# A hybrid attention, state-space and expert layer on eight cores: expert rows change DMA engine by two ranks, and the last v tiles by a second exchange

**Profiler page.** One profiled execution on the slowest core, in us unless ns is written; L12 is line 12 of the kernel. 1 busy time (PEld: TensorE's weight loads), 2 busy tenths in 40 slices (PEclk: granted clock), 3 DMA queues, 4 the chain that ended last, 5 costly groups with the idle time before them and its releaser, 6 DMA issues.

```text
span 430.6 us, 8989 instructions; the slowest of 8 cores (424.0 to 430.6 us)
## 1 busy us (share of the span) xinstructions
PE 369.1 (86%) x3852; PEld 251.3 (58%) x3852; DVE 162.8 (38%) x399; ACT 107.4 (25%) x217; POOL 70.5 (16%) x83
## 2 busy tenths in 40 slices
PE   6999999999998999855666670887989999999993
PEld 5777777778557668710223240776876666767630
DVE  3738453225342133010300750794723344333311
ACT  2213004000253010000001122456653343433310
POOL 0003000000000000000100165223224444444000
PEclk9899999999999999966665796699899999999999
DMA  8999999999999999999999999999999999999991
GB/s 196 321 343 348 359 342 336 346 342 341 347 349 343 323 331 355 337 346 342 341 344 347 347 317 339 345 320 337 343 336 341 333 337 334 317 335 343 340 352 75
DMA packets 16526, 141.75 MB, mean 329 GB/s; under 512 B 3153, under 2 KB 3699, under 8 KB 4343
## 3 DMA queue, kind: packets, MB, share of 16 engines
q1 hardware_dynamic: 6718, 82.23, 55.9%
q0 software_dynamic: 9472, 57.80, 39.5%
q10 hardware_dynamic: 296, 1.14, 0.9%
HBM read 150.21 MB, written 0.26 MB: 349 GB/s over the span
## 4 chain that ended last, share of the span: by engine, by line
PE 55%; DMA 29%; DVE 7%; ACT 3%; issue 2%; another core or an unknown queue 2%; SPq 1%; DVEq 0%; POOLq 0%; ACTq 0%
DMA ring<-in_weights 21%; PE ps L660 15%; PE ps L998 11%; DMA ring<-in_v_tab,swapped 6%; PE ps L1010 6%; PE ps L647 5%; PE ps L1083 4%; DMA ring<-in_u_tab,eidx 2%; PE ps L879 2%; PE ps L1019 1%; PE ps L804 1%; PE ps L794 1%; DVE first L1493 1%; PE ps L684 1%
## 5 line engine op out<-in xcount | busy, mean ns | idle before, releaser
L660 PE MATMUL ps<-xg,ring 128*128 128x256 f32 x320 | 73.7, 389 | 3.9 <-DMA ring<-in_weights 3.4
L660 PEld LDWEIGHTS ps<-xg,ring 128*128 128x128 f32 x320 | 61.0, 193 | 16.4 <-DMA ring<-in_weights 4.0
L998 PEld LDWEIGHTS ps<-consts,ring 128*128 128x128 f32 x480 | 54.8, 147 | 25.0 <-issue 16.7
L998 PE MATMUL ps<-consts,ring 128*128 128x128 f32 x480 | 63.7, 286 | 5.9 <-ACT conv L588 3.4
L647 PE MATMUL ps<-ring,uq 128*32 128x256 f32 x256 | 23.8, 523 | 10.7 <-DMA ring<-in_weights 9.5
L588 ACT ACTIVATE vx<-ps 128x512 f32<-128x512 f32 x44 | 24.9, 600 | 27.4 <-PE ps L998 25.5
L443 POOL DMA_INDIRECT ring<-in_u_tab,wanted x26 | 25.7, 989 | 36.6 <-PE ps L998 18.2
L1083 PE MATMUL ps<-ring,vx 128*32 128x512 f32 x224 | 29.6, 603 | 2.0 <-DMA ring<-in_v_tab,swapped 2.0
L1555 DVE COPY conv<-ps 128x512 f32<-128x512 f32 x22 | 15.2, 692 | 35.3 <-PE ps L998 33.8
L422 POOL IOTA rs_row<- 128x128 f32 x1 | 0.2, 232 | 170.4 <-DVE uq L1430 170.4
L588 ACT ACTIVATE conv<-ps 128x512 f32<-128x512 f32 x42 | 23.7, 601 | 16.8 <-PE ps L998 14.7
(11 more groups left out here) (320 smaller groups left out, 439.5 us busy)
## 6 DMA issues: line engine op xcount, KB each, us to landing
ring<-in_weights SPq DMA_DIRECT2D x37, 2048.0 KB, 33.7
ring<-in_x_t SPq DMA_DIRECT2D x4, 512.0 KB, 11.0
ring<-in_weights SPq DMA_DIRECT2D x2, 1024.0 KB, 12.3
conv<-in_subkeys ACTq DMA_DIRECT2D x1, 1024.0 KB, 15.1
ring<-in_u_tab,wanted POOLq DMA_INDIRECT x26
ring<-in_v_tab,swapped POOLq DMA_INDIRECT x21
hops<-uq POOLq DMA_DIRECT2D x8, 32.0 KB, 9.9
out<-vx SPq DMA_DIRECT2D x2, 128.0 KB, 1.8
```

Of the source, the lines that this page charges most:

```text
L660: last = pe.matmul(ps[:, m % 2, 0:W], slab(n)[:, c * P:(c + 1) * P], xg[:, c, :], start=(c == 0), stop=(c == NC - 1))
L998: last = pe.transpose(ps[:, turn_bank(4 * at + q), i * P:(i + 1) * P], row(m)[:, c * P:(c + 1) * P], ident)
```

**Starting point.**

| | us |
|---|---|
| median of 3 runs | 437.66 (435.49 to 449.25) |
| the profiled execution, its own time | 432.34 |
| its span on the slowest core (core 1) | 430.6 |
| spans of the eight cores | 424.0 to 430.6 |

**Reference program.**

```python
def peer_ffn(hx, wq, subkeys, u_tab, v_tab):
    hf = hx.reshape(t, d)
    q = (hf @ wq).reshape(t, PEER_HEADS, 2, PEER_QDIM // 2)
    sc = jnp.einsum('thcd,hckd->thck', q, subkeys).astype(jnp.float32)
    v1, i1 = lax.top_k(sc[:, :, 0], PEER_TOPK)
    v2, i2 = lax.top_k(sc[:, :, 1], PEER_TOPK)
    cand = (v1[..., :, None] + v2[..., None, :]).reshape(t, PEER_HEADS, PEER_TOPK * PEER_TOPK)
    cidx = (i1[..., :, None] * PEER_NKEYS + i2[..., None, :]).reshape(t, PEER_HEADS, PEER_TOPK * PEER_TOPK)
    top_s, pos = lax.top_k(cand, PEER_TOPK)
    eidx = jnp.take_along_axis(cidx, pos, axis=-1)
    gates = jax.nn.softmax(top_s, axis=-1)
...
    def blk(args):
        xb, ib, gb = args
        pre = jnp.einsum('td,tkd->tk', xb, u_tab[ib])
        act = jax.nn.gelu(pre, approximate=False) * gb
        return jnp.einsum('tk,tkd->td', act, v_tab[ib])
```

**Change tried.** The gathers of u tiles 0 to 3 now wait for `rows_ready` as the other tiles of stage 0 do, and leave out repeats too; `eidx` is gone. The exchange for v tiles 8 to 27 uses two ranks of each engine: one by the repeats that stay with it (all u tiles, and v tiles 0 to 7), one by the repeats of the lists that move (tiles 8 to 27). The engine with the fewest staying repeats gets the lists with the most moving ones. The repeats received go through the same product as the row ids (one column more), and v tiles 28 to 31 are exchanged a second time, ranked by the total after the first exchange. This second round runs in items 12 to 14 of the loop over tiles, on PE and VectorE.

```diff
-RAW = 4
 LEAD = 12
 IDS_AFTER = 3
 SHARED = 11
 PLACES_AFTER = 6
+AGAIN_AFTER = 12
...
-SWAPPED_FROM = 8
+SWAPPED_FROM, AGAIN_FROM = 8, 28
...
-                if table == "u" and n < RAW:
-                    pool.wait_ge(eidx_ready, 1)
-                    at = eidx[:, 0, n:n + 1]
-                elif table == "v" and n >= SWAPPED_FROM:
-                    pool.wait_ge(swapped_ready, 1)
+                if table == "v" and n >= SWAPPED_FROM:
+                    pool.wait_ge(swapped_ready, 2 if n >= AGAIN_FROM else 1)
                     at = swapped[:, n - SWAPPED_FROM:n - SWAPPED_FROM + 1]
                 else:
                     pool.wait_ge(rows_ready, n // 8 + 1)
...
-            def sum_repeats():
-
-                pe.wait_ge(repeats_ready, 1)
-                pe.matmul(ps[:, 5, 0:P], total.broadcast_to([P, P]), same_engine, start=True, stop=True)
-                pe.matmul(ps[:, 5, P:P + 1], same_engine, total, start=True, stop=True).then_inc(repeats_summed, 1)
-
-            def turn_places():
-
-                pe.wait_ge(places_known, 1)
-                pe.matmul(ps[:, 5, 2 * P:3 * P], place_in.broadcast_to([P, P]), ident, start=True, stop=True) \
+            def sum_repeats(turn):
+
+                if turn:
+                    pe.wait_ge(swapped_ready, 1)
+                    pe.wait_ge(sums_kept, 2)
+                else:
+                    pe.wait_ge(repeats_ready, 1)
+                for n in range(2):
+                    pe.matmul(ps[:, 5, n * P:(n + 1) * P], totals[:, n:n + 1].broadcast_to([P, P]), same_engine,
+                              start=True, stop=True)
+                pe.matmul(ps[:, 5, 2 * P:2 * P + 2], same_engine, totals, start=True, stop=True).then_inc(repeats_summed, 1)
+
+            def turn_places(turn):
+
+                pe.wait_ge(places_known, turn + 1)
+                pe.matmul(ps[:, 5, 3 * P:4 * P], place_in.broadcast_to([P, P]), ident, start=True, stop=True) \
                   .then_inc(places_turned, 1)
 
-            def swap_rows():
-
-                pe.wait_ge(swap_ready, 1)
-                pe.matmul(ps[:, 5, 3 * P:3 * P + TILES - SWAPPED_FROM], swap, wanted_f, start=True, stop=True) \
-                  .then_inc(rows_swapped, 1)
+            def swap_rows(turn):
+
+                pe.wait_ge(swap_ready, turn + 1)
+                if turn:
+                    pe.matmul(ps[:, 5, 0:moves - kept_moves], swap_again, wanted_f[:, kept_moves:moves], start=True, stop=True) \
+                      .then_inc(rows_swapped, 1)
+                else:
+                    pe.matmul(ps[:, 5, 0:moves + 1], swap, wanted_f, start=True, stop=True).then_inc(rows_swapped, 1)
 
             def swap_weights(group):
 
@@ -1071,7 +1082,8 @@
                 pe.wait_ge(weights_ready, n + 1)
                 if n >= 2:
                     pe.wait_ge(spread_ready, group - 1)
-                pe.matmul(ps[:, 4 + n % 2, 0:P], swap, spread[:, 4 * group:4 * group + 4, :].rearrange("p n t -> p (n t)"),
+                pe.matmul(ps[:, 4 + n % 2, 0:P], swap_again if 4 * group >= AGAIN_FROM else swap,
+                          spread[:, 4 * group:4 * group + 4, :].rearrange("p n t -> p (n t)"),
                           start=True, stop=True).then_inc(weights_swapped, 1)
...
                 if item == PLACES_AFTER:
                     places_by_token()
-                    sum_repeats()
+                    sum_repeats(0)
                 elif item == PLACES_AFTER + 2:
                     add_gates(0)
                     add_gates(1)
-                    turn_places()
+                    turn_places(0)
                 elif item == PLACES_AFTER + 3:
-                    swap_rows()
+                    swap_rows(0)
                     pe.wait_ge(swapped_ready, 1)
                     add_gates(2)
                     add_gates(3)
                 elif item == PLACES_AFTER + 4:
                     turn_sums()
+                elif item == AGAIN_AFTER:
+                    sum_repeats(1)
+                elif item == AGAIN_AFTER + 1:
+                    turn_places(1)
+                elif item == AGAIN_AFTER + 2:
+                    swap_rows(1)
...
             def count_repeats():
 
-                chained(dve.tensor_copy(wanted_f, wanted[:, :, :].rearrange("p s k -> p (s k)")[:, SWAPPED_FROM:TILES]))
-                link(dve.tensor_reduce(repeats, again[:, :, :].rearrange("p s k -> p (s k)"), AX_X, ALU.add))
-                dve.tensor_scalar(total, repeats, float(ENGINES), engine, ALU.mult, ALU.add).then_inc(repeats_ready, 1)
-
-            def rank_engines():
-
-                dve.wait_ge(repeats_summed, 1)
-                link(dve.tensor_copy(rank, ps[:, 5, P:P + 1]))
-                link(dve.tensor_scalar(fewer, ps[:, 5, 0:P], rank, None, ALU.is_lt))
-                link(dve.tensor_reduce(rank, fewer, AX_X, ALU.add))
-                chained(dve.scalar_tensor_tensor(out=place_out, in0=rank, scalar=-1.0, in1=lane, op0=ALU.mult, op1=ALU.add))
-                dve.tensor_scalar(place_in, rank, lane, -float(P - LANES), ALU.add, ALU.add).then_inc(places_known, 1)
-
-            def take_places():
-
-                dve.wait_ge(places_turned, 1)
-                dve.tensor_scalar(swap, ps[:, 5, 2 * P:3 * P], place_out, None, ALU.is_equal).then_inc(swap_ready, 1)
+                flags = again[:, :, :].rearrange("p s k -> p (s k)")
+                chained(dve.tensor_copy(wanted_f[:, 0:moves], wanted[:, :, :].rearrange("p s k -> p (s k)")[:, SWAPPED_FROM:TILES]))
+                chained(dve.tensor_reduce(early_repeats, flags[:, 0:SWAPPED_FROM], AX_X, ALU.add))
+                chained(dve.tensor_reduce(repeats_moved, flags[:, SWAPPED_FROM:AGAIN_FROM], AX_X, ALU.add))
+                chained(dve.tensor_reduce(repeats_last, flags[:, AGAIN_FROM:TILES], AX_X, ALU.add))
+                link(dve.tensor_reduce(repeats_at, flags, AX_X, ALU.add))
+                link(dve.tensor_tensor(repeats_at, repeats_at, early_repeats, ALU.add))
+                link(dve.tensor_scalar(totals[:, 0:1], repeats_at, float(ENGINES), engine, ALU.mult, ALU.add))
+                dve.tensor_scalar(totals[:, 1:2], repeats_moved, float(ENGINES), engine, ALU.mult, ALU.add).then_inc(repeats_ready, 1)
+
+            def rank_engines(turn):
+
+                dve.wait_ge(repeats_summed, turn + 1)
+                link(dve.tensor_copy(ranks, ps[:, 5, 2 * P:2 * P + 2]))
+                for n in range(2):
+                    link(dve.tensor_scalar(fewer, ps[:, 5, n * P:(n + 1) * P], ranks[:, n:n + 1], None, ALU.is_lt))
+                    link(dve.tensor_reduce(ranks[:, n:n + 1], fewer, AX_X, ALU.add))
+                chained(dve.scalar_tensor_tensor(out=place_out, in0=ranks[:, 1:2], scalar=-1.0, in1=lane, op0=ALU.mult, op1=ALU.add))
+                dve.tensor_scalar(place_in, ranks[:, 0:1], lane, -float(P - LANES), ALU.add, ALU.add).then_inc(places_known, 1)
+
+            def take_places(turn):
+
+                settle()
+                dve.wait_ge(places_turned, turn + 1)
+                dve.tensor_scalar((swap, swap_again)[turn], ps[:, 5, 3 * P:4 * P], place_out, None, ALU.is_equal) \
+                   .then_inc(swap_ready, 1)
 
             def take_rows():
 
                 dve.wait_ge(rows_swapped, 1)
-                dve.tensor_copy(swapped[:, :], ps[:, 5, 3 * P:3 * P + TILES - SWAPPED_FROM]).then_inc(swapped_ready, 1)
+                chained(dve.tensor_copy(swapped[:, 0:kept_moves], ps[:, 5, 0:kept_moves]))
+                link(dve.tensor_tensor(repeats_at, repeats_at, ps[:, 5, moves:moves + 1], ALU.add))
+                link(dve.tensor_scalar(totals[:, 0:1], repeats_at, float(ENGINES), engine, ALU.mult, ALU.add))
+                dve.tensor_scalar(totals[:, 1:2], repeats_last, float(ENGINES), engine, ALU.mult, ALU.add) \
+                   .then_inc(swapped_ready, 1)
+
+            def take_last_rows():
+
+                dve.wait_ge(rows_swapped, 2)
+                dve.tensor_copy(swapped[:, kept_moves:moves], ps[:, 5, 0:moves - kept_moves]).then_inc(swapped_ready, 1)
...
                 copy_turned(at, item)
+                if item == AGAIN_AFTER:
+                    rank_engines(1)
+                if item == AGAIN_AFTER + 1:
+                    take_places(1)
+                if item == AGAIN_AFTER + 2:
+                    take_last_rows()
```

More of the change, by code:

```diff
@@ L234, in layer @@
         eidf = sb("eidf", [P, STAGES, TOP])
-        eidx = sb("eidx", [P, STAGES, TOP], U32)
         gsum = sb("gsum", [P, STAGES, 2])
@@ L258, in layer @@
         spare_bias = bias[:, :, :].rearrange("p g s -> p (g s)")
+        swap_again = lane_of
         fewer = part(spare_bias, 0, P)
-        wanted_f = part(spare_bias, P, TILES - SWAPPED_FROM)
-        engine, lane, repeats, total, rank, place_in, place_out = (part(spare_bias, 2 * P + n, 1) for n in range(7))
+        moves = TILES - SWAPPED_FROM
+        kept_moves = AGAIN_FROM - SWAPPED_FROM
+        wanted_f = part(spare_bias, P, moves + 1)
```

(20 more changed lines are left out.)

**Outcome.** Slower: a run takes 1.1% more time than it did.

| | median us | runs | ratio to before (95% interval) |
|---|---|---|---|
| before | 435.98 | 17 | |
| after the change | 441.27 | 17 | 1.0113 (1.0088 to 1.0138) |

The changed kernel is slower by 1.1%, about 4.9 us. The medians take in every execution and lie 5.3 us apart; the ratios leave out those in which the cores of one die ran longer at a lower clock, and 1.13% of 435.98 us is 4.9 us. The profiled execution after the change took 441.33 us, and its slowest core, core 2, has a span of 439.5 us (all cores: 431.0 to 439.5).

The account below looks back on a forecast made before the run. The DMA engines were taken to bound the kernel where the change acts. 437.7 - 2.5 (balance) - 0.3 (rows saved) + 2.5 (later start) = 437.4, put at 437.0 us, as the median of before seemed a little high; range 432.5 to 441.5.

Parts of the forecast that it names:

- what bounds the kernel: Where the change acts, the DMA engines bound the kernel: mean share 1.00 from 350 to 400 us.
- an idle stretch isn't given back by slack elsewhere: Around the first u gathers: some 2.5 us of idle DMA engines that a stream bound by DMA never gets back.
- the added work of PE and VectorE: Second exchange, some small operations on each engine: should cost nothing, as work ahead of the last v rows has slack.
- the length of the idle stretch: First u gather waits until 251.65 instead of 245.02, 6.6 us more; weights fill part, engines idle some 2.5 us.
- The other half of that step: From 245 to 253 us: if half of what moved was weights, they last 4 us alone during the added wait.
- the balance: Tail: perfect balance would end 3.2 us earlier; two ranks and a second exchange should take 2.5 us off.
- the rows saved: First four u tiles: leaving out repeats saves few rows, as few picks come before them; estimate 0.3 us.
- The strongest case for the slower side: Weights nearly through at 245 us: whole 6.6 us lost, ranks balance no better, time near 444 us; slower by over 2% 0.04.

Follow-up runs that it names:

- the second measurement: The changed kernel as it is, run once more beside the kernel before on the same chip: 445.83 us against 439.94, ratio 1.0120 (1.0071 to 1.0168).
- the late start alone: Kernel before with its first four u tiles also waiting for the search of repeats, old single-rank exchange kept: 446.82 us, ratio 1.0192 (1.0019 to 1.0365).

**Why the prediction was wrong.**

The prediction was 437.0 us, no change, with a range of 432.5 to 441.5: a later start of the gathers was to cost 2.5 us, a better balance to bring the same back. The kernel took 441.27 us, just inside that range, but it became slower by 1.13% (interval 0.88% to 1.38%), 4.9 us, and the two terms don't cancel. The prediction also set out from 437.7 us, the median of three executions; over 17 the kernel before took 435.98.

**The main cause.** The kernel is bound by its DMA engines, and the change leaves them idle for 8 us or so between the last weights and the first expert rows. With the first four u tiles made to wait for the search of repeats, and nothing else changed, the kernel was slower by 1.9% (interval 0.2% to 3.7%); with both new exchanges and the first four tiles read raw, it was faster by 0.27% (0.9973, interval 0.9948 to 0.9999). Between these two the time follows the idle stretch. The missing DMA work is 22 us times the unused share of the DMA engines from 240 to 262 us, as the median of the cores: it is 8.8 us in the changed kernel (ratio 1.0113), 3.6 us when two matmuls are moved out of the way of the search (1.0056), 1.8 us when two of the four tiles are read raw (0.9990) and 0.4 us when all four are (0.9973). Putting all four back is worth 1.4%, 6.1 us, which is the cost of the late start less the rows that it saved.

**Right: what bounds the kernel, and that an idle stretch isn't given back by slack elsewhere.** The share of the DMA engines from 350 to 400 us was 1.00 before and is 0.99 after. The prediction held that a stream bound by DMA never gets an idle stretch back. Of the missing work a large part is paid in time: when moving two matmuls made the missing work shrink from 8.8 to 3.6 us, the ratio fell from 1.0113 to 1.0056, 2.5 us; when two raw tiles made it shrink to 1.8 us, by 1.2% (1.0113 or, on the same chip, 1.0120, to 0.9990), 5.4 us or a little more.

**Right: the added work of PE and VectorE costs nothing.** With all of it and the first four tiles read raw the kernel is no slower than before (0.9973).

**Wrong: the length of the idle stretch, 2.5 us in the sum.** The prediction took 6.6 us as the added delay and let the weights that were still queued fill 4 us of it. This step turned the result. The missing work measured 8.8 us in the traced execution and 7.6 in another, and cost some 6 us. Three things were missed:

- *The delay was read from one core, and one of the quickest.* On core 1 before the change 6.6 us lay between the ids and the search's result. On core 2 of the same trace it was 10.6 us (ids at 242.59, result at 253.17), its median over the eight cores is 9.65 us, and in the trace after the change the first gather started 8.1 to 13.2 us behind the ids. The search instruction takes 1.2 us and some 1.5 us follow it; the rest, 8.0 us on core 2, is the path before it. PE had two matmuls of 128x512 in front, 2.0 us each on core 2, and had to wait for a copy on ScalarE, before it spread the ids in 3.4 us. Before the change only the fifth gather and the later ones waited for this path, and the four raw tiles gave the DMA engines work meanwhile, so it could be long without harm. Moved out of the way, those two matmuls gave 3.4 us back (median delay of the gather 10.8 to 7.4 us).
- *The path runs at half clock on most cores.* In the windows of core 2 the granted clock is 0.50 from 246 to 250 us and 0.52 from 250 to 252, that is mostly 1.2 of 2.4 GHz, after PE had waited for weights (3.3 us just before 242.27). The sixteen transposes that spread the ids took 1.96 us on core 1 before the change, where the granted clock was 1.00, and 3.42 us here; after the change seven of the eight cores have 3.42 to 3.68 us, before it four of eight had 3.67. The Trainium skill, in "TensorE: Matmul & The Clock Gate", section "What's actually happening", tells of these two levels, with the lower one after idleness; the trace agrees, as the granted clock of core 2 is 0.92 from 240 to 242 us, in which PE did nothing, and 0.50 in the next 2 us.
- *A gather's own lead time.* The first gather after the change began at 256.02 us on core 2, and from 256 to 258 us the DMA share was still 0.30, at 41 GB/s; on cores 0, 3 and 7 it was 0.00 in the first 2 us from the gather's start. In the first 4 us the median core misses 2.2 us of work. Before, this lead was hidden behind the weights. The Trainium skill, in "DMA: Bandwidth & Descriptors", section "Anatomy of one DMA — SWDGE (gpsimd) path", puts a fixed cost of about 2 us on a DMA that GpSimd issues, mostly in its completion; here the chain shows 5.96 us from the gather's start to the landing of its 1 MB. Where the time is spent comes out differently: the empty windows lie ahead of the rows, not behind them, and the measurement decides.

The other half of that step held at the median, with a wide spread: between the ids and the first gather, 10.6 us in the median, 4.4 us of full work still moved (2.3 to 6.3 us by core), where the prediction had 4. So 6.6 us are missing ahead of the gather and 2.2 us behind its start, together the 8.8. The weights weren't the error, the delay and the gather's lead were.

**Wrong in size: the balance, 2.5 us in the sum.** It is 1.2 us by the ratio (0.9973, interval 0.9948 to 0.9999) and 0.7 us by the medians, so barely clear of nothing. On the slowest core of the kernel with both exchanges and the four tiles read raw the tail still ends 2.9 us behind a perfect balance, where it was 3.2 us before. With the two-rank exchange but no second one the ratio was 0.9996 (0.9974 to 1.0019), no gain that can be measured. Why the counts of repeats balance the engines so little wasn't tested; it stays open.

**Right in size: the rows saved, 0.3 us.** That was the term for leaving out repeats in the first four u tiles. The gather queue of core 1 moved 57.80 MB before and 57.68 MB after. At 335 GB/s those 0.12 MB are 0.4 us; no run has this saving alone.

**Why the loss is 4.9 us and not 8.** With 8.8 us missing in place of 0.4, and 1.2 us gained by the balance, one would add up to 7.2 us; the first measurement gives 4.9, and the second, with 7.6 us missing, 5.3. Averaged over the eight cores instead of taken from the slowest, the account closes better. By the median span of each core the kernel with all four tiles raw is 0.7 us below before, that with two raw tiles level with it, that with the two matmuls moved 2.3 us above and the changed kernel of the second measurement 5.7 us above; so against the first of these, 0.7, 3.0 and 6.4 us are paid for 1.4, 3.1 and 7.5 us more of missing work (means of the cores). With the late start alone, 7.0 us are paid for 7.5. In single executions the stretch differs from core to core (DMA share 0.54 to 0.74 after the change), and only the slowest core sets the time. Why the first measurement has only 4.9 us stays open: the profiled execution may have had a longer hole than the others, or up to 2 us are given back later. The strongest case for the slower side in the prediction, 444 us with the whole 6.6 us lost, had weights that were nearly through; they weren't, with 4.4 us of work left, but the delay was longer than 6.6 us, and the time lies between the two cases.

**What to carry to other kernels.**

A transfer that gets a new condition is priced from the whole path to that condition, on every core and at the clock that this stretch has, not from the instruction that computes it: work that nothing waited for may have grown long unseen. Where DMA bounds the kernel, count what is queued at the moment when one stream ends and the next isn't known yet; a few transfers that need nothing computed, even with some rows too many, are worth more than the bytes that they waste (two raw tiles of 1 MB took the 1.2% loss away). A change made of an early and a late part is best measured in its parts: here one part gained 0.27% and the other lost several times that.

**What the runs showed of the hardware.**

A row that the gather leaves out is still a packet. On core 1 the gather queue has 9472 packets before and after, while the packets under 512 B rise from 3153 to 3168 and the bytes fall by 0.12 MB, which is 15 rows of 8 KB (page of core 1, before and after):

```profile
DMA packets 16526, 141.75 MB, mean 329 GB/s; under 512 B 3153, under 2 KB 3699, under 8 KB 4343
```

```profile
DMA packets 16526, 141.63 MB, mean 323 GB/s; under 512 B 3168, under 2 KB 3714, under 8 KB 4358
```
